# Compression weights through bf16 copies in DRAM, and a new order between compression and attention

**Trace summary.** One profiled execution on the slowest core, in us unless ns is written; L12 is line 12 of the kernel. 1 busy time (PEld: TensorE's weight loads), 2 busy tenths in 40 slices (PEclk: granted clock), 3 DMA queues, 4 the chain that ended last, 5 costly groups with the idle time before them and its releaser, 6 DMA issues.

```text
span 1728.0 us, 39948 instructions; the slowest of 8 cores (1717.3 to 1728.0 us)
## 1 busy us (share of the span) xinstructions
PE 1556.8 (90%) x14440; PEld 883.4 (51%) x14440; DVE 737.0 (43%) x1616; ACT 932.6 (54%) x1278; POOL 203.5 (12%) x259
## 2 busy tenths in 40 slices
PE   5899999778888888787878789999999999999997
PEld 2556656655555555555555554444444444444443
DVE  2234333266666675656455542332340440540522
ACT  3455543188988989898979793332230330330311
POOL 4000113001111110101010101222100000000000
PEclk9999999778999999899989899999999999999999
DMA  9543336632333232324142468110356365364443
GB/s 177 128 110 113 112 109 106 97 64 46 58 53 64 41 64 39 64 39 71 33 64 39 70 164 245 49 49 25 102 176 208 113 192 186 115 190 159 147 147 121
DMA packets 156418, 179.32 MB, mean 104 GB/s; under 512 B 62273, under 2 KB 124538, under 8 KB 154052
## 3 DMA queue, kind: packets, MB, share of 16 engines
q1 hardware_dynamic: 132244, 129.53, 25.6%
q0 software_dynamic: 23984, 47.22, 17.4%
HBM read 192.05 MB, written 48.53 MB: 139 GB/s over the span
## 4 chain that ended last, share of the span: by engine, by line
PE 67%; ACT 14%; issue 7%; DVE 5%; DMA 4%; SPq 2%; DVEq 0%; POOL 0%; ACTq 0%; POOLq 0%
PE pair L1011 65%; ACT arena L931 11%; DMA arena<-w1v 2%; DMA arena<-xf 1%; DVE arena L1527 1%; DMA arena<-h_own 1%; PE pair L1020 1%; DVE arena L1579 1%; ACT arena L1007 1%; ACT arena L1001 1%; ACT arena L942 1%; PE pair L1257 1%; DVE arena L1597 0%; SPq L666 0%; PE pair L1284 0%
## 5 line engine op out<-in xcount | busy, mean ns | idle before, releaser
L1011 PE MATMUL pair<-arena 128*128 128x512 bf16 (+10 forms) x13724 | 1520.1, 272 | 124.2 <-ACT arena L931 70.1
L1011 PEld LDWEIGHTS pair<-arena 128*128 128x128 bf16 (+2 forms) x13724 | 838.5, 100 | 775.7 <-issue 237.9
L931 ACT ACTIVATE arena<-pair 128x1024 bf16<-128x1024 f32 x620 | 596.8, 1033 | 84.2 <-PE pair L1011 81.0
L963 ACT ACTIVATE arena<-pair 128x512 f32<-128x512 f32 x128 | 76.0, 597 | 314.7 <-PE pair L1011 313.0
L1723 DVE SCALAR_TENSOR_TENSOR arena<-pair,arena 128x512 bf16<-128x512 f32 x128 | 88.0, 690 | 116.6 <-ACT arena L963 116.6
L1527 DVE TENSOR_TENSOR arena<-arena 128x528 bf16<-128x528 bf16 x272 | 114.1, 457 | 2.6 <-ACT arena L923 1.9
L1686 DVE TENSOR_TENSOR arena<-pair,arena 128x512 f32<-128x512 f32 x32 | 20.5, 685 | 199.4 <-PE pair L1011 199.4
L829 POOL DMA_DIRECT2D wf_bf<-wf x64 | 31.7, 495 | 343.2 <-ACT arena L931 336.8
L1706 DVE TENSOR_TENSOR arena<-pair,arena 128x512 f32<-128x512 f32 x32 | 22.1, 692 | 109.8 <-PE pair L1011 109.7
L951 ACT ACTIVATE arena<-pair 128x512 f32<-128x512 f32 x32 | 19.1, 597 | 91.9 <-PE pair L1011 91.9
L849 POOL TENSOR_TENSOR arena<-arena 128x512 bf16<-128x512 f32 x32 | 40.5, 1264 | 137.4 <-DVE arena L1709 137.4
(11 more groups left out here) (144 smaller groups left out, 767.0 us busy)
## 6 DMA issues: line engine op xcount, KB each, us to landing
arena<-wf_bf SPq DMA_DIRECT2D x256, 128.0 KB, 3.3
arena<-wf_bf SPq DMA_DIRECT2D x128, 256.0 KB, 4.1
arena<-xf SPq DMA_DIRECT2D x32, 512.0 KB, 4.3
wf_bf<-wf POOLq DMA_DIRECT2D x64, 256.0 KB, 4.7
arena<-xo SPq DMA_DIRECT2D x16, 512.0 KB, 4.7
out<-arena SPq DMA_DIRECT2D x15, 512.0 KB, 5.4
h_own<-arena POOLq DMA_DIRECT2D x8, 512.0 KB, 5.1
q_own<-arena POOLq DMA_DIRECT2D x8, 512.0 KB, 3.0
```

The source lines that it names most:

```text
L931: e.activation(Pts[n % 9], scores(u)[:, :], AF.Exp, scale=SCALE).then_inc(*e_ex.up(u))
L963: e.activation(sqr[n % 2], up_bank(stl, ffc)[:, 0:512], AF.Square).then_inc(*g_sq.up(n))
L1011: return e.matmul(o, lhsT, rhs, start=first, stop=last, skip_group_check=True)
```

**Starting point.**

| | us |
|---|---|
| median of 3 runs | 1739.22 (1736.6 to 1847.48) |
| the profiled execution's own time | 1729.59 |
| its span, slowest core (cores 1717.3 to 1728.0) | 1728.0 |
| PE busy in the span | 1556.8 (90%) |
| ACT busy | 932.6 (54%) |
| DVE busy | 737.0 (43%) |
| POOL busy | 203.5 (12%) |
| DMA arena<-w1v in the chain that ended last | 2% |

**Computes.**

```python
def compress_blocks(kv, pe, w1, w2):          # for k and for v; CMP_BLOCK 32, stride 16, 255 blocks
    idx = np.arange(nc)[:, None] * CMP_STRIDE + np.arange(CMP_BLOCK)[None, :]
    blk = kv[:, idx] + pe[:, None, :]
    blk = blk.transpose(0, 3, 1, 2, 4).reshape(B, G, nc, CMP_BLOCK * DH)
    return jax.nn.silu(blk @ w1) @ w2           # w1 [2048, 256], w2 [256, 64]
...
    h = rms_norm(x, g_attn[l])
    z = h @ w_in[l]
    o_fox = fox_attention(...)
    o_nsa = nsa_attention(...)                  # compressed, selected and window branches
    merged = jax.nn.sigmoid(g_a) * (o_fox @ w_br_fox[l]) + jax.nn.sigmoid(g_b) * (o_nsa @ w_br_nsa[l])
    x = x + merged @ w_out[l]
    h = rms_norm(x, g_mlp[l])
    x = x + jnp.square(jax.nn.relu(h @ w_ff1[l])) @ w_ff2[l]
    return rms_norm(x, g_final)
```

**Patch.** The host lays either first-layer table out as 64 rows of 8192 values. In projection steps 4 and 5 the Pool queue makes a bf16 copy of each in DRAM, in four pieces, between the stores of h and q. The SyncE queue loads the tables from these copies, in 4 KB rows without conversion. The second layer of k moves between the two halves of v's first layer, into bank 7; that of v moves behind the first two score units of attention, into bank 5, and each is copied out at once. VectorE's clearings and e_go move behind the first step of the attention loop, and only Pool, SyncE and VectorE itself still wait for e_go. The compressed branch of the first query block is placed one unit later.

```diff
     fox, win, slc = units_of(SEQ[0])
+    at[0] = 1
     chain = chain_of(SEQ[0], len(fox) + len(win))
+    at[0] = 0
     yield ("wg", SEQ[0])
     yield ("wx", SEQ[0])
...
+    w1_bf = [nc.dram_tensor(n + "_bf", [64, 8192], BF16, kind="Internal").ap() for n in ("w1k", "w1v")]
...
-            return c_kco.at(1)
+            return c_h1o.at((1, 1, 1))
         b = in6[n - 1]
         return {"c_qk": lambda: k_ex.at(b[1:3]), "c_tr": lambda: k_eT.at(b[1:3]), "c_pn": lambda: k_pno.at(b[1]),
...
             load_q(e, g)
+
+        for kv, (W1, ld, freed) in enumerate(((W1K, ld_w1k, a_vs.at(31)), (W1V, ld_w1v, a_fm.at((7, 16))))):
+            e.wait_ge(*st_w1[kv].at(3))
+            e.wait_ge(*freed)
+            src = w1_bf[kv].rearrange("d (l n) -> d l n", n=256)
+            for half in range(2):
+                for lq in range(4):
+                    ls = slice(lq * 8, lq * 8 + 8)
+                    e.dma_start(out=W1[half * 64:(half + 1) * 64, ls, :], in_=src[:, ls, :]).then_inc(*ld.up((half, lq), 16))
 
         e.wait_ge(*c_h1.at((1, 1)))
...
     def pool(e):
-        def load_w1(nm, W1, ld):
-            src = D[nm].rearrange("(l d) n -> d l n", d=64)
-            for half in range(2):
-                for lq in range(4):
-                    e.dma_start(out=W1[half * 64:(half + 1) * 64, lq * 8:(lq + 1) * 8, :],
-                                in_=src[:, lq * 8:(lq + 1) * 8, :]).then_inc(*ld.up((half, lq), 16))
-
         e.dma_start(out=identb, in_=D["ident"][:, :]).then_inc(*ld_const.up("ident", 16))
...
                             in_=rows_s[hs].rearrange("h (o n) -> h o n", o=1).broadcast_to([2, 128, 384])).then_inc(*st_bc.up(("s", stl - 3), 16))
+            if stl in (4, 5):
+                kv = stl - 4
+                for lq in range(4):
+                    cs = slice(lq * 2048, lq * 2048 + 2048)
+                    e.dma_start(out=w1_bf[kv][:, cs], in_=D["w1v" if kv else "w1k"][:, cs]).then_inc(*st_w1[kv].up(lq, 16))
             if stl == 2:
                 e.dma_start(out=KS0[64:128, :], in_=D["ind"][:, :]).then_inc(*ld_ind.up(0, 16))
...
-                e.wait_ge(*a_vs.at(31))
-                load_w1("w1k", W1K, ld_w1k)
             e.wait_ge(*a_fmD.at((stl, 14)))
             e.wait_ge(*a_fmA.at((stl, 15)))
             e.dma_start(out=q_dram[stl], in_=qst).then_inc(*st_q.up(stl, 16))
-        e.wait_ge(*a_fm.at((7, 16)))
-        load_w1("w1v", W1V, ld_w1v)
-
         e.wait_ge(*e_go.at())
...
-        e.wait_ge(*e_go.at())
         for s in ORDER:
             kind, g = s[0], s[1]
             if kind == "wx":
...
+        def second_k():
+            e.wait_ge(*c_w2p.at())
+            for g in range(2):
+                for w in range(2):
+                    c0 = 8 - 8 * w
+                    for hc in range(2):
+                        i_ = mm(e, bank(7)[:, g * 256:g * 256 + 255], W2Kp[:, w, hc, :], a1T[:, g, hc, c0:c0 + 255],
+                                (g, w, hc) == (0, 0, 0), (w, hc) == (1, 1))
+            i_.then_inc(*c_k2.up())
+
         e.wait_ge(*c_peb.at())
         for n in k_order(7)[4:]:
             e.wait_ge(*fm_out(7, n))
...
                     e.wait_ge(*c_h1o.at((0, hc, 1)))
+                if (kv, hc) == (1, 1):
+                    second_k()
                 for l in range(32):
                     for g in range(2):
                         r0 = g * 64
                         i_ = mm(e, bank(3 + (4 * kv + 2 * hc + g) % 4)[:, 0:255], W1[r0:r0 + 64, l, hc * 128:(hc + 1) * 128],
                                 SRC[r0:r0 + 64, l % 16, l // 16:l // 16 + 255], l == 0, l == 31)
                 i_.then_inc(*c_h1.up((kv, hc)))
-        e.wait_ge(*v_step.at("nc"))
-        e.wait_ge(*c_w2p.at())
-        e.wait_ge(*c_h1o.at((1, 1, 1)))
-        for g in range(2):
-            if g > 0:
-                e.wait_ge(*c_kco.at(0))
-            for w in range(2):
-                c0 = 8 - 8 * w
-                for hc in range(2):
-                    i_ = mm(e, bank(0)[:, 0:255], W2Kp[:, w, hc, :], a1T[:, g, hc, c0:c0 + 255], (w, hc) == (0, 0), (w, hc) == (1, 1))
-            i_.then_inc(*c_k2.up(g))
+        def second_v():
+            e.wait_ge(*c_h1o.at((1, 1, 1)))
             for ch in range(2):
-                if (g, ch) != (0, 0):
-                    e.wait_ge(*c_vco.at((g, 0) if ch else (g - 1, 1)))
-                for w in range(2):
-                    c0 = 8 - 8 * w + ch * 128
-                    for hc in range(2):
-                        i_ = mm(e, bank(1)[:, 0:64], a1T[:, 2 + g, hc, c0:c0 + 128], W2Vp[:, w, hc, :], (w, hc) == (0, 0), (w, hc) == (1, 1))
-                i_.then_inc(*c_v2.up((g, ch)))
+                for g in range(2):
+                    n = ch * 2 + g
+                    for w in range(2):
+                        c0 = 8 - 8 * w + ch * 128
+                        for hc in range(2):
+                            i_ = mm(e, bank(5)[:, n * 64:n * 64 + 64], a1T[:, 2 + g, hc, c0:c0 + 128], W2Vp[:, w, hc, :],
+                                    (n, w, hc) == (0, 0, 0), (w, hc) == (1, 1))
+            i_.then_inc(*c_v2.up())
 
         def turn_outputs(g):
             e.wait_ge(*o_nb.at(g))
...
                 i_ = e.transpose(bank(6, BF16)[:, 512 + c * 128:512 + (c + 1) * 128], onb2[:, c * 128:(c + 1) * 128], identb)
             i_.then_inc(*o_tr.up(g))
 
-        e.wait_ge(*e_go.at())
+        e.wait_ge(*v_step.at("nc"))
+        e.wait_ge(*c_peW.at(1))
         e.wait_ge(*ld_ind.at(1))
         for s in ORDER:
             kind, g = s[0], s[1]
...
                     e.wait_ge(*e_ex.at(units[n - 2]))
+                elif n == 1:
+                    e.wait_ge(*c_h1o.at((1, 0, 0)))
                 js = slice(j * 128, (j + 1) * 128)
                 if ph == "fox":
...
+                    if n == 1:
+                        i_.then_inc(*e_qk.up(u))
+                        second_v()
+                        continue
                 elif ph == "win":
                     for b in range(2):
                         r0 = b * 64
...
                 for h in range(8):
-                    if ti == 0 and h == 0 and (g, ph) != (SEQ[0], "fox"):
-                        e.wait_ge(*e_fin.at(branch_before(g, ph)))
+                    if ti == 0 and h == 0:
+                        e.wait_ge(*(c_vco.at() if (g, ph) == (SEQ[0], "fox") else e_fin.at(branch_before(g, ph))))
                     V = VPs[j % 8][:, h, 0:65] if ph == "fox" else (VW if ph == "win" else VS)[:, j, h // 4, :]
                     c = (FOX_COL if ph == "fox" else NSA_COL)[h]
                     i_ = mm(e, bank(4 + h // 4)[:, (h % 4) * 65:(h % 4) * 65 + 65], Pt[:, c:c + 128], V, ti == 0 and h % 4 == 0, False)
...
                     e.wait_ge(*ld_q[buf(g)].at((g, 2)))
+                    if g == SEQ[0]:
+                        e.wait_ge(*c_kco.at())
                 if pr == 0:
                     e.wait_ge(*read6(s))
...
             v.memset(QA[b][0:64, 4:8, :], 0.0)
+        v.wait_ge(*c_k2.at())
         for g in range(2):
-            v.wait_ge(*c_k2.at(g))
-            v.tensor_copy(KCc[g * 64:(g + 1) * 64, 0:255], bank(0)[g * 64:(g + 1) * 64, 0:255]).then_inc(*c_kco.up(g))
-            for ch in range(2):
-                v.wait_ge(*c_v2.at((g, ch)))
-                v.tensor_copy(VCA[:, ch, g, :], bank(1)[:, 0:64]).then_inc(*c_vco.up((g, ch)))
-        v.memset(ebf[:, :, :], 0.0)
-        v.memset(accp, 0.0).then_inc(*e_go.up())
-        v.wait_ge(*e_go.at())
+            i_ = v.tensor_copy(KCc[g * 64:(g + 1) * 64, 0:255], bank(7)[g * 64:(g + 1) * 64, g * 256:g * 256 + 255])
+        i_.then_inc(*c_kco.up())
 
         for s in ORDER:
             kind, g = s[0], s[1]
...
             ncol = min(255, 16 * g + 15)
             if kind == "wg":
                 nj = 2 * g + 2
-                if g != SEQ[0]:
-                    v.wait_ge(*e_wx.at(earlier(g)))
+                v.wait_ge(*(c_h1.at((1, 1)) if g == SEQ[0] else e_wx.at(earlier(g))))
                 v.tensor_tensor(wgt[:, 0:nj, :], NCt[:, 0:nj, :], NCB[:, g:g + 1, :].broadcast_to([128, nj, 8]), ALU.subtract).then_inc(*e_wg.up(g))
+                if g == SEQ[0]:
+                    v.memset(ebf[:, :, :], 0.0)
+                    v.memset(accp, 0.0).then_inc(*e_go.up())
+                    v.wait_ge(*e_go.at())
+                    v.wait_ge(*c_v2.at())
+                    v.tensor_copy(VCA, bank(5)[:, 0:256].rearrange("p (c g d) -> p c g d", c=2, g=2)).then_inc(*c_vco.up())
             elif kind == "vp":
                 j = s[2]
...
+    by_row = lambda a: f(a)[0].reshape(32, 64, 256).transpose(1, 0, 2).reshape(64, 8192)
...
-        pek=f(inp["cmp_pe_k"])[0], pev=f(inp["cmp_pe_v"])[0], w1k=f(inp["cmp_w1_k"])[0], w1v=f(inp["cmp_w1_v"])[0],
+        pek=f(inp["cmp_pe_k"])[0], pev=f(inp["cmp_pe_v"])[0], w1k=by_row(inp["cmp_w1_k"]), w1v=by_row(inp["cmp_w1_v"]),
```

(3 more changed lines are left out.)

**Predicted.** TensorE and its waits were taken to set the compression stage, exps attention. 5.2 + 0.8 + 5.8 - 0.7 - 1 + 1 = 11.1 us off 1739 gave 1728 us, 8 in 10 between 1720 and 1735.

**After the run.** Run time went up by 0.7%.

The kernel became slower by 0.7%: ratio 1.007, 95% interval 1.0044 to 1.0096. The profiled execution took 1745.18 us against 1729.59 before. The medians of all six executions, 1792.55 and 1793.35, hold some in which a whole die ran at a lower clock, and the ratio leaves those out.

A forecast was written before the change was run, and what follows sets the result against it.

The forecast's parts named there:

- charged 1 us for delayed x tiles: Projections: DRAM copies read 4 MB and write 2 MB through the DMA engines that load x; charged 1 us.
- The wait for the second table: Compression stage: TensorE's wait for the second weight table was to go entirely, 5.2 us.
- 0.8 us of the first: Compression stage: of TensorE's 1.62 us wait for the first weight table, 0.8 us was to go.
- The first exp of scores: Start of attention: first exp of scores could come at 342.0 instead of 348.36, 6.3 us sooner; 5.8 counted.
- the sum: Projections to first exp: 5.2 + 0.8 + 5.8 - 0.7 - 1 + 1 = 11.1 us, all on the path.
- The strongest way to the other side: Projection steps 4 and 5: copies delay x and stores, some 8 us each; 1749 us; no chance of its own.

**Why the prediction was wrong.**

The cause of the outcome is the DRAM copies, by the place at which they were put. Put alone into the kernel before, they made it slower by 1.6%, 28 us. Placed some 18 us later in the same two projection steps, with everything else of the change as it is, the kernel took 0.9927 of the time of before instead of 1.007.

- **The copies were charged 1 us for delayed x tiles; they cost 24.8 us.** This step failed. The projections load an x tile every few microseconds into two buffers, and at the place where the copies were put ScalarE uses a tile 7.7 us after it is asked for. With two broadcasts (for the window and selection tables) and four copies given to the Pool queue just ahead of it, the tile landed after 18.2 us in the mean of eight cores, so ScalarE waited 10.6 us in the one step and 10.9 in the other, and TensorE behind it. The charge was taken from a mean: the DMA engines are some 40% busy in the projections, and 6 MB are little. A mean over 43 us doesn't show what one tile waits for. The trace of the kernel before did show it: on its slowest core this tile took 7.5 us to land behind the broadcasts alone, against 7.7 us of slack, so nothing more could be put ahead of it. And a conversion of the same size, 256 KB of bf16 from f32, landed in 4.7 us by the page of the kernel before; an estimate from that is 18.8 us for four in a row (measured with the broadcasts moved away: 14.1 for all four).
- **The wait for the second table was to go, 5.2 us, and 0.8 us of the first.** Both went on every core. The 5.2 us were those of the slowest core; in the mean of eight cores the wait was 3.1 us, from 1.5 to 5.2, and only one core waited for the first table.
- **The first exp of scores was to come 5.8 us sooner behind the first layer.** From VectorE's copy of v's position sums, 2 us into v's first layer, to the first exp the time fell from 17.7 to 10.6 us, 7.1 us. The order alone gives 4.9 of it, the new loads with the old order 2.1. With both, TensorE was granted its full clock, 2.4 GHz, from 337 to 357 us on core 7, where before it had 0.67 of it around the wait.
- **Without the charge for the copies the sum was 12.1 us; from last projection to first exp the change gave 11.6.** The mechanism of the gain was right, and nothing of it was seen to be lost later: attention took 700.2 us before and 699.7 after. That the sum fits so closely is part luck: up to VectorE's copy of v's position sums 6.0 us were counted and 4.5 came, behind it 6.1 were counted and 7.1 came. The order and the loads alone gave 3.3 and 6.0 us, together 11.6, 2.3 more than their sum; with the order alone the tables are still waited for, and 1.5 us longer in that one execution.
- **The strongest way to the other side was named, and given too little weight.** It said that the copies delay x, cost 8 us in each of two steps and leave 6 us of gain, with 1749 us. The ratio measured, 1.007, is 1751 us from 1739, but 1749 is near it by luck: the copies cost 12.4 us in each step, and the gain was 11.6, so two errors cancel. A delay of x that the trace of before left no room for deserved more than a range that ended at 1735.
- **The first theory behind the result looked at the copies alone, and missed as well.** It held that four copies in a row are too long for the tile's slack. One copy behind the broadcasts still cost 8.7 us of projections, four copies with no broadcasts ahead let the x tile land in 6.3 us at the same place, and four copies later in the step, where a tile has 11.6 us of slack, let it land in at most 10.8. What counts is all that the Pool queue has under way when the tile is asked for: 4.8 us more of it in the kernel before, with the broadcasts alone, 5.0 with four copies alone, 22.3 with both, whose lengths (14.0 and 14.1 us) add up to most of the 31.5 measured. Why SyncE's queue gets so small a share until then, the runs don't show.

In the stretch from 190 to 200 us the Pool queue took 90.1% of the 16 DMA engines with 290 packets, and SyncE's queue 3.6% with 27. The Trainium skill ("Trainium Kernel Development and Optimization", Key Constraints) says that DMAs issued by different engines run on the same 16 DMA engines and interleave; the trace agrees, as both queues moved in that stretch. The Trainium skill ("DMA: Bandwidth & Descriptors", Queues, rings and completion order) adds that an engine takes turns between queues, and takes a whole packet of typically 9 to 17 descriptors in its turn. Whether the uneven 290 against 27 come from turns of unequal size no run here shows.

**What to carry to other kernels.**

A transfer moved off one critical wait lands on somebody else's: before placing it, list the loads that run beside it with the time between their issue and their use, and place it where that time is longest, not where the DMA share is low on average. The same copies cost 24.8 us at one place of the step and next to nothing 18 us later. Count in what is already there: here the broadcasts had used up the tile's slack before the change, and no copy was needed to see it. When two gains stand behind each other on a path, try them together, since each alone can look like noise.

**What the runs showed of the hardware that was not expected.**

- An x tile on SyncE's queue lands about when the Pool queue's transfers issued ahead of it have landed. Over the nine kernels, eight cores each, 1675 x tiles were asked for between 60 and 285 us: with less than 2 us left until the last landing of what the Pool queue had been given, they took 4.0 us in the mean (3.2 to 6.7), with 4 to 6 us left 5.9, with 8 to 11 left 9.7, and with 20 to 25 left 19.1 (16.9 to 20.3). This is a relation read from the traces; the other direction, x holding up the Pool queue, may be part of it.
- Two broadcasts of 384 and 192 KB keep the Pool queue for 14.0 us, as long as four conversions of 256 KB (14.1): on core 7 the smaller one alone landed 14.5 us after its issue.
- The same copies, four in a row, land in 9.5 us each (median, core 3) at the late place and in 13.3 us right behind the broadcasts.
- Loads of 4 and 8 KB are as exposed as large ones: moved behind the late broadcasts, the forget bias and the position table were waited for 3.97 and 2.45 us on core 0, and held TensorE for 6.8 us.
